# Expert loop of a mixture-of-experts block: the token turn placed ahead of both turns of the activation rows

### Which function is being tuned?

```python
def hier_moe(h, w_rg, b_rg, w_re, b_re, w_gate, w_up, w_down):
    ...                                    # router: each token picks 2 experts and their weights
    xs = xt[row_tok].reshape(nblk, MOE_BLOCK, D)
    def expert_block(args):
        xb, e = args
        return (jax.nn.silu(xb @ w_gate[e]) * (xb @ w_up[e])) @ w_down[e]
    ys = lax.map(expert_block, (xs, blk_e)).reshape(P, D)
    y = jnp.zeros((T, D), ys.dtype).at[row_tok].add(ys * row_w[:, None].astype(ys.dtype))
    return y.reshape(B, S, D).astype(h.dtype)

x = x + hier_moe(rmsnorm_2(x, norm2_g[l]), ...)   # D = 1024, w_gate and w_up 1024 x 512, w_down 512 x 1024
```

### What was edited?

In TensorE's list for an expert, the turn of the next expert's token rows (with its wait for the gather) now stands ahead of the turn of hidden part a, and so the turns of hidden part a and part b stand together. In VectorE's list, the copies of the turned token rows now stand ahead of the copy of turned hidden part a. The last expert has no token turn and is unchanged.

```diff
@@ TensorE
                 gate_up_a(s, s, ex["gua"])
                 gate_up_b(s, s, ex["gub"])
-                pe.wait_ge(ex["hida"], e + 1)
-                turn_hidden_a(ex["hta"])
                 if not last:
 
                     t = 1 - s
                     pe.wait_ge(gather[t], (turns_of + s) * 16 + 16)
                     turn_tokens(xs[0:BLK, t, :], ex["xt"])
+                pe.wait_ge(ex["hida"], e + 1)
+                turn_hidden_a(ex["hta"])
                 pe.wait_ge(ex["hidb"], e + 1)
                 turn_hidden_b(ex["htb"])
                 pe.wait_ge(ex["hTa"], e + 1)
@@ VectorE
                 hidden_a(e + 1)
                 hidden_b(e + 1)
-                turned_hidden_a(e + 1)
                 if not last:
                     turned_tokens(1 - s, e + 2)
+                turned_hidden_a(e + 1)
                 turned_hidden_b(e + 1)
```

### What does the profiler show before the change?

The page is one execution under the profiler, slowest core; times in us unless marked ns, Lnnn a source line. Parts: engine busy times, 40 slices in busy tenths (PEclk is TensorE's granted clock), DMA queues, the critical chain, the costliest instruction groups (busy, mean ns, idle before and its releaser), DMA issues.

```text
span 2105.4 us, 22432 instructions
## 1 busy us (share of the span) xinstructions
PE 1994.5 (95%) x9141; PEld 966.1 (46%) x9141; DVE 597.1 (28%) x1383; ACT 368.4 (17%) x805; POOL 62.4 (3%) x106
## 2 busy tenths in 40 slices
PE   7999999989999999899999999999699999999994
PEld 3544456444444444344656544445344444444442
DVE  3376565221010000441422522013322222222223
ACT  3332365110000000211233320001011111111110
POOL 0000000000000000100000000000000000000001
PEclk9999879999999999899865799999699999999997
DMA  3212200142211222251210011243299999999995
GB/s 129 101 40 80 80 1 1 40 165 80 79 67 56 80 80 80 81 109 61 80 40 1 0 53 40 80 189 139 100 385 386 388 387 391 397 397 394 397 404 193
DMA packets 83814, 329.03 MB, mean 156 GB/s; under 512 B 7895, under 2 KB 9044, under 8 KB 75564
## 3 DMA queue, kind: packets, MB, share of 16 engines
q1 hardware_dynamic: 71900, 287.37, 35.9%
q0 software_dynamic: 7632, 26.11, 4.5%
q10 hardware_dynamic: 4224, 14.76, 1.8%
HBM read 305.41 MB, written 22.81 MB: 156 GB/s over the span
## 4 chain that ended last, share of the span: by engine, by line
PE 92%; DVE 4%; issue 1%; ACT 1%; DMA 1%; POOL 0%; SPq 0%; POOLq 0%; DVEq 0%; ACTq 0%
PE ps L774 16%; PE ps L1016 11%; PE ps L800 11%; PE ps L688 7%; PE ps L869 6%; PE ps L1024 5%; PE ps L1044 5%; PE ps L945 5%; PE ps L720 4%; PE ps L1051 3%; PE ps L743 3%; PE ps L965 3%; PE ps L695 3%; PE ps L731 2%; PE ps L875 1%
## 5 line engine op out<-in xcount | busy, mean ns | idle before, releaser
L1016 PE MATMUL ps<-W,yT 128*64 128x512 f32 x1024 | 229.8, 602 | 1.1 <-DVE yT L1898 1.1
L800 PE MATMUL ps<-hT,W 128*128 128x512 f32 x512 | 222.0, 596 | 1.1 <-DVE hT L1419 1.1
L774 PE MATMUL ps<-W 128*128 128x512 f32 x512 | 220.2, 592 | 1.5 <-DVE W L1620 1.5
L800 PEld LDWEIGHTS ps<-hT,W 128*128 128x128 f32 x512 | 98.0, 192 | 124.7 <-issue 123.2
L774 PEld LDWEIGHTS ps<-W 128*128 128x128 f32 x512 | 97.1, 190 | 123.9 <-issue 121.5
L688 PE MATMUL ps<-hT,W 128*128 128x512 f32 (+1 forms) x336 | 148.4, 600 | 1.3 <-DVE hT L1419 1.3
L1016 PEld LDWEIGHTS ps<-W,yT 128*64 128x64 f32 x1024 | 71.3, 138 | 144.4 <-issue 143.0
L869 PE MATMUL ps<-hT,W 128*128 128x512 f32 x272 | 122.8, 611 | 0.0
L1024 PE MATMUL ps<-W,yT 128*32 128x256 f32 x2048 | 117.1, 380 | 0.0
L1044 PE MATMUL ps<-W,yT 128*64 128x512 f32 x512 | 116.9, 598 | 0.0
L945 PE MATMUL ps<-hT,W 128*128 128x512 f32 x256 | 110.2, 592 | 0.0
(11 more groups left out here) (294 smaller groups left out, 1964.8 us busy)
## 6 DMA issues: line engine op xcount, KB each, us to landing
W<-in_w_expert_gate SPq DMA_DIRECT2D x32, 2048.0 KB, 17.3
W<-in_w_expert_up SPq DMA_DIRECT2D x32, 2048.0 KB, 21.8
W<-in_w_expert_down SPq DMA_DIRECT2D x32, 2048.0 KB, 22.3
W<-in_w_in SPq DMA_DIRECT2D x16, 2048.0 KB, 7.5
W<-in_w_up SPq DMA_DIRECT2D x8, 2048.0 KB, 8.5
W<-in_w_down SPq DMA_DIRECT2D x8, 2048.0 KB, 7.8
y_scratch<-mix ACTq DMA_DIRECT2D x32, 384.0 KB, 9.1
W<-in_w_out SPq DMA_DIRECT2D x4, 2048.0 KB, 8.0
```

The costliest lines, as they stand in the source:

```text
L774: ins = pe.matmul(ps[:, bank, :], lhs(8 * q + k, i), ring_view(c, KT, 512)[:, k, :], start=(q == 0 and k == 0), stop=(q == nchunk - 1 and ...
L800: ins = pe.matmul(ps[:, 4 + f % 4, :], ring_view(s, KT, 512)[:, k, j * P:(j + 1) * P], hT[:, k, :], start=(k == 0), stop=(k == KT - 1))
L1016: ins = pe.matmul(ps[64 * part:64 * part + 64, 2, :], xsT[:, x_slot, k, 0:64], wviews[s][part][:, k, :], start=(k == 0), stop=(k == KT - 1))
```

### How long did it take before?

| | us |
|---|---|
| time before, median of 3 runs | 2119.71 (2109.24 to 2131.83) |
| the profiled execution, its time | 2107.31 |
| its span in the profile | 2105.4 |
| TensorE busy | 1994.5 (95%) |
| VectorE busy | 597.1 (28%) |
| ScalarE busy | 368.4 (17%) |

### What was predicted before the run?

The prediction took TensorE to bound the expert loop. A down product 0.7 us later for each of 31 experts sums to 22 us, nothing taking it back, giving 2141 us against 2120 us, range 2128 to 2152.

### Faster or slower?

Slower: a run takes 0.9% more time than it did.

The kernel became slower. Over 40 runs of each, the median went from 2112.11 us to 2131.17 us, and the ratio of after to before is 1.009 with a 95% interval of 1.0074 to 1.0105, which is 19 us of 2112. The profiled execution has a span of 2126.4 us against 2105.4 us.

A forecast was written before the change was run, and what follows sets the result against it.

The forecast's parts named there:

- What bounds the loop: In the expert loop TensorE was taken as the bound, busy all the time at full clock, despite DMA share 1.01.
- Main cause: VectorE's token copies, now ahead, take 0.94 us; the copy of turned hidden a and the down product come later, by 0.7 us.
- TensorE's order costs nothing: TensorE's three turns before the down product take the same 0.55 + 0.81 + 0.42 us reordered, still ending at about 1716.9.
- The size: Down product starts near 1717.55 instead of 1716.88, 0.7 us later per expert; 31 x 0.7 = 22 us.
- waking TensorE: Between VectorE's copy of turned hidden a and the down product, an estimated 0.1 us to wake TensorE.
- The absolute time: Whole kernel: 2141 us predicted, right at 1% above the time before, range 2128 to 2152.
- The rival: Weight stream paces the expert loop, TensorE's new wait replaces a hidden one, time stays 2120 us; no separate chance given.

### Why was the prediction right?

The forecast was slower by 22 us, at 2141 us in the range 2128 to 2152; measured was 19 us slower, at 2131 us. The sign and the mechanism held. The forecast was called right at 1% and gave 0.54 to a loss of over 1% and 0.44 to one within it; the measured 0.9% is the less likely side of a nearly even split.

**What bounds the loop.** The forecast said that TensorE does, at full clock with no waits. It held: the change added 0.70 us of TensorE idle time for each of 31 experts ahead of the down product, 21.6 us in all. The time followed with 19 us; the turns themselves were 0.08 us shorter per expert in the new order.

**Main cause.** The two token copies that now stand ahead in VectorE's list make each of 31 down products 0.62 us later. VectorE works its list in order. With the token copies ahead, the copy of turned hidden a started at 1705.47, right behind them, though its turn was over by about 1704.96 (times of one expert in the trace of the kernel after), and TensorE had nothing to do until it was done. The down product began 2.41 us behind the first turn where it had been 1.79, and 31 x 0.62 = 19 us. With VectorE's list alone put back the kernel took 2120.4 us against 2112.1 before, a ratio of 1.0029 (0.9992 to 1.0066), and an expert took 18.00 us where it had been 17.84 before and 18.47 after. With VectorE's list alone in the new order it took 2161.6 us, more than with the whole change. With one of the two token copies moved back behind the copy of hidden a an expert took 18.00 us again. Thus, on the way from before over TensorE's new list to the whole change, 0.16 of the 0.62 us is TensorE's order and 0.46 is the second token copy. On the other way the parts are not the same: VectorE's new list alone makes the down product 1.08 us later, since the token copies must then wait for a token turn that comes second, and TensorE's new list on top of it takes 0.46 us of this away.

**TensorE's order costs nothing.** This point failed, by little, and without harm to the sum. The forecast said that the three turns take the same time in any order and end at the same moment, and so put the whole loss on VectorE. They in fact got shorter, 1.71 us in place of 1.79. What it left out is how much work stands between the turn of hidden a and the product that needs it. Before, the token turn and the turn of hidden b were that work; with TensorE's new order alone only the turn of hidden b was left, and even an immediate copy made the product 0.15 us late. In the changed kernel this is hidden inside the longer wait for VectorE, which the forecast had counted in full.

**The size.** The forecast was 0.67 us, rounded to 0.7, of which 0.1 was an estimate for waking TensorE. The wake took 1705.94 - 1705.88 = 0.06 us. So 0.62 was measured where 0.7 was taken, 19 us in place of 22: 0.03 of the 0.08 is the rounding, 0.03 the wake, and 0.02 that the copy ended 2.35 us behind the first turn, where 17.46 - 15.09 = 2.37 was forecast.

**The absolute time.** 2141 us started from a median of three runs, 2119.71 us. With 40 runs the kernel before has 2112.11 us. Of the 9.8 us by which the forecast is too high, 7.6 come from there and 2.2 from the size of the wait. That the range held is no luck of errors that cancel: both errors went the same way.

**The rival.** The forecast named one way to no loss: that the weight stream paces the loop. It doesn't, but it was closer to doing so than the DMA share of 1.01 could show, since the share stays 1.01 at 380 as at 394 GB/s. In the kernel before, the up weights took 18.0 us to land early in the loop and 23.4 us late, of 24.4 they had. With a quarter of the down product's part a left out on TensorE in the kernel before, the stream did become the pace from the eleventh expert on, at 17.57 us per expert where TensorE's work alone took 16.99. With the same work left out in both kernels the change of order cost 6.6 us of the loop and not 18.8.

### What carries over to other kernels?

When two engines pass work to and fro, order each list by who waits next: the result that the bound engine needs first goes first in its helper's list, and work with slack, here the tokens of the next expert, goes behind it or into a gap that exists anyway. On the bound engine, independent work is worth most between a producer and the product that needs its result; put ahead of both it can't hide what lies between them. And a DMA share near 1 says little about the limit (here it was 1.01 at 380 and at 409 GB/s): follow the time from issue to landing along the loop, against the time until the data is needed.

### What did the runs show of the hardware?

**Short idle times went with a loss of clock.** With VectorE's list alone in the new order, TensorE sat idle for 1.02 us ahead of the down product of each expert but the last, and in 11 of the 32 experts its part a ran partly at the lower level: the granted clock was 0.50 in a window inside one of them, and this part took 5.35 us in place of 3.65. The 11 came in groups of 5, 4 and 2 experts in a row. This is one profiled execution, but all four runs of this kernel (2158.20 to 2169.34 us) lie above the 2146 us that the delay of 31 x 1.08 us alone would give. With 0.70 us idle per expert, in the changed kernel, the clock stood at 1.00 in every window from 1530 to 2040 us. That the idle time is the cause isn't shown by a run of its own, and what fixes which experts are hit wasn't tried. The Trainium skill, "TensorE: Matmul & The Clock Gate", section "Part 1: The HAM clock gate", gives the clock gate two states, 1.2 and 2.4 GHz; the 0.50 and 1.00 of these windows agree.

**The weight stream's limit.** With a quarter of the down product's part a left out, the kernel before waited on the stream and moved 402 to 409 GB/s in windows of 100 and 110 us; 7.08 MB per expert (three loads of 2048 KB, and 96 rows of 4 KB in and out) in 17.57 us are 403 GB/s. The Trainium skill, "DMA: Bandwidth & Descriptors", section "Where 436 GB/s comes from", gives about 358 GB/s as the limit of one core towards HBM, worked out as half of what a stack gives, and says that it binds transfers between HBM and SBUF. This kernel ran on one core only, the measured number is higher, and it decides.
